# A streaming encoder layer on eight cores: the normalised rows of both RMSNorms transposed by the DMA instead of TensorE

## The chip, the cores and the metric

The kernel runs on all eight cores of one Trainium2 chip. Each core gets one request of 8192 frames of 1024 channels (`x`) and two short requests of 32 frames each (`xs`), and the same weights. No core talks to another. The metric is the time in microseconds of the slowest core. Each core has five engines that run in parallel, each through its own list of instructions in order: TensorE (PE), VectorE (DVE), ScalarE (ACT), GpSimd (POOL) and SyncE (SP), which here only issues DMAs.

## What is computed

One layer: RMSNorm, one projection to 2560 columns, two mixers (a windowed mean and a gated linear recurrence, HGRN2), an output projection with RMSNorm and residual, then RMSNorm, SwiGLU, RMSNorm and residual.

```python
def rmsnorm(x, g):
    xf = x.astype(jnp.float32)
    y = xf * lax.rsqrt(jnp.mean(xf * xf, axis=-1, keepdims=True) + EPS)
    return (y * g.astype(jnp.float32)).astype(x.dtype)

def layer(x, ...):
    h = rmsnorm(x, g_pre_mix)                      # norm 1
    z = h @ w_in                                   # 1024 -> 2560: u, q, f, i (v), g
    ...                                            # pooling mixer on u, HGRN2 on q, f, v, gate g
    y_mix = jnp.concatenate([y_pool.astype(x.dtype), y_hg], axis=-1) @ w_out
    x = x + rmsnorm(y_mix, g_post_mix)
    h2 = rmsnorm(x, g_pre_ffn)                     # norm 2
    f = (jax.nn.silu(h2 @ w_gate) * (h2 @ w_up)) @ w_down
    x = x + rmsnorm(f, g_post_ffn)
```

The change concerns `h` and `h2` alone: both are made with frames on the 128 partitions and are needed with channels on the partitions, as the operand of the next product, and each has a weight (`g_pre_mix`, `g_pre_ffn`) for every channel.

## The kernel before

The 8192 frames are cut in 16 tiles of 512 (t = 1 to 16), each tile in four pieces of 128 frames (j = 0 to 3); t = 0 is the pair of short requests. The stages of different tiles are interleaved in one list of items, `items`, which is made once, by `plan`, and which every engine walks from front to back, doing its own part of each item. So the list alone sets the order of work on each engine; an engine that waits holds up everything of its own that stands behind.

In the steady state, period p has two stages. In stage A (`plan_a`), TensorE runs the 44 products G and U (gate and up, eight matmuls each, L897) of tile p; between them stand the mixer items of tile p+1 and the first norm of tile p+2: N1S (sum of squares, ACT), N1R (root, POOL), N1C (ACT writes the normalised piece in bf16 to one of two buffers `xn`, L960), N1T. In stage B (`plan_b`), it runs F (output projection of tile p+1, eight groups of eight, L886), then D (down projection of tile p, L911) alternating with W (input projection of tile p+2, L774 and L780); between them stand FQ (DVE takes a finished pair of F banks out of PSUM, L1190), FR (residual, L1199) and the second norm of tile p+1: N2S, N2C (ACT writes `xn`, L1049), N2T.

N1T and N2T are the items that the change touches. TensorE turns the 128x1024 piece in `xn` with eight 128x128 transposes into one PSUM bank (L763). DVE then multiplies it by the norm's weight while it copies it to `actT` or `actF` (L1104). ACT may write the piece after next into the same `xn` as soon as the eight transposes are done (`free_xn`).

An F group needs its PSUM bank back: F of piece 2 uses the banks of piece 0 and waits for the DVE's FQ of piece 0. In the DVE's list the fourth N1T stands right ahead of that FQ.

The weights (24 blocks of up to 1 MB for a tile) are read again for every tile into four ring slots. SP issues each load (LR, L1373) when TensorE has finished with the block four before it, and walks the same item list; its waits go through L361. From tile 2 on SP issues only these loads, those of `x` (XL, L1385) and a few stores.

Of the kernel before, what the change touches and what calls it, by code (L numbers as in the profile page):

```python
# [10 lines left out]
ALU = mybir.AluOpType  # L11
# [4 lines left out]
NFC = DFF // 128  # L16
# [278 lines left out]
    return merge(main, side)  # L295


def block_of(it):
    if it[0] == "W":
        return (("win", WB[it[2]]), max(it[1], 1))  # L300
    if it[0] == "F":
        return (("wout", it[3]), max(it[1], 1))
    if it[0] in ("G", "U"):
        return (("wgu", it[2] // 2), max(it[1], 1))
    if it[0] == "D":
        return (("wdn", (it[2], it[3])), max(it[1], 1))
    return None
# [56 lines left out]
def build_program(NT=NT_FULL):  # L364
# [15 lines left out]
    def sem(name):  # L380
        return stack.enter_context(nc.semaphore(name))
# [37 lines left out]
    xn = [sb(f"xn{i}", [128, D], BF16) for i in range(2)]  # L419
# [66 lines left out]
    def no(*it):  # L486
        return where[it]
# [9 lines left out]
    for it in items:  # L497
        k = it[0]
        if k == "W":
            put(rotation["W"] % 3 if it[1] < 2 else (4, 7)[rotation["W"] % 2], it)  # L500
            rotation["W"] += 1
        elif k in ("G", "U"):
            put(rotation["GU"] % 3, it)
            rotation["GU"] += 1
        elif k == "O":
            put(3, it)
        elif k == "P":
            for c in pair_of(it[1], it[3]):
                put((4, 6, 7)[rotation["P"] % 3], (k, it[1], it[2], c))
                rotation["P"] += 1  # L510
        elif k in ("A", "E", "NK", "TL", "N1T"):
            put(5, it)
        elif k == "N2T":
            put(5 if it[1] == 2 else 5 + it[2] % 2, it)
        elif k == "F":
            put(2 * (it[2] % 2) + it[3], it)
        elif k == "D" and it[3] == 0:
            put(6 if it[1] == 0 else it[4], (k, it[1], it[2], it[4]))
        elif k == "WPT":
            put(0, it)  # L520
        elif k == "WF":
            for g in range(4):
                put(rotation["W"] % 3, (k, it[1], g))
                rotation["W"] += 1

    xn_of, xn_prev, on_xn = {}, {}, {}
    jk_prev, on_jk = {}, None
    nx = 0
    for it in items:
        if it[0] in ("N1C", "N2C"):  # L530
            xn_of[it] = nx % 2
            xn_prev[it] = on_xn.get(nx % 2)
            on_xn[nx % 2] = it
            nx += 1
        if it[0] in ("N1S", "N2S", "FQ", "OS", "DQ"):
            jk_prev[it] = on_jk
            on_jk = it
# [42 lines left out]
    st_y = [[sem(f"st_y{i}_{j}") for j in range(4)] for i in range(3)]  # L580
    ld_ring = [sem(f"ld_ring{i}") for i in range(NSLOT)]
    ld_cast = [sem(f"ld_cast{i}") for i in range(NSLOT)]
    st_ring = [sem(f"st_ring{i}") for i in range(NSLOT)]

    def x_of(t, j):
        return xs_sb[:, :] if t == 0 else xb[t % 3][:, j, :]
# [4 lines left out]
    def actT_of(t):  # L591
        return actT_s if t == 0 else actT_p[:, :, :]

    def actF_of(t):
        return aF_s[:, :, :] if t == 0 else actF_p[:, :, :]
# [40 lines left out]
    def bank16(key):  # L636
        return bank(key).bitcast(BF16)
# [79 lines left out]
    def tensor_program(h):  # L717
        q = Mono(h)
# [20 lines left out]
        for it in items:  # L739
# [6 lines left out]
            elif k == "WF":  # L746
# [3 lines left out]
                for g in range(4):  # L750
                    take(("WF", it[1], g))
                    h.matmul(bank(("WF", it[1], g)), wpT[:, g, :], wp_x[:, g, :], start=True, stop=True).then_inc(
                        S["fold_full"], 1)
            elif k in ("N1T", "N2T"):
                t, j = it[1], it[2]
                P = pt(t)
                a = "n1" if k == "N1T" else "n2"
# [157 lines left out]
    def scalar_program(h):  # L915
# [6 lines left out]

        def free_xn(it):
            prev = xn_prev[it]
            if prev is not None:
                a = "n1t_full" if prev[0] == "N1C" else "n2t_full"
                q.wait_ge(S[a], no(prev[0][0:2] + "T", prev[1], prev[2]))

# [140 lines left out]
    def vector_program(h):  # L1069
# [6 lines left out]
        for it in items:  # L1076
# [20 lines left out]
            elif k in ("N1T", "N2T"):  # L1097
# [1 line left out]
                P = pt(t)  # L1099
                a = "n1t" if k == "N1T" else "n2t"  # L1100
                dst = actT_of(t) if k == "N1T" else actF_of(t)
                q.wait_ge(S[a + "_full"], no(*it))
                g8 = gpre if k == "N1T" else gffn
                h.tensor_tensor(dst[:, :, j * 128:j * 128 + P],  # L1104
                                bank16(it).rearrange("p (c t) -> p c t", t=128)[:, :, 0:P],
                                g8.unsqueeze(2).to_broadcast([128, 8, P]), ALU.mult).then_inc(S[a + "_evac"], 1)
            elif k == "GA":
                t, hd = it[1], it[2]
                T = tk(t)
# [226 lines left out]
    def sync_program(h):  # L1336
        q = Mono(h)
        h.dma_start(out=xs_sb[:, :], in_=xs_d).then_inc(S["ld_xs"], 16)
        h.dma_start(out=stc[:, 0, 0:128], in_=cid_d).then_inc(S["ld_ident"], 16)
        h.dma_start(out=gpre, in_=gpre_d.rearrange("(k p) -> p k", p=128), allow_slow_non_contiguous=True).then_inc(  # L1340
            S["ld_ident"], 16)
        for j in range(4):
            h.dma_start(out=x_of(1, j), in_=x_d[j * 128:(j + 1) * 128, :]).then_inc(ld_x[1][j], 16)
        for dst, src in consts:
            h.dma_start(out=dst, in_=src, allow_slow_non_contiguous=True).then_inc(S["ld_const"], 16)  # L1345
        q.wait_ge(S["hist_zero"], 1)
        for c in range(2):
            h.dma_start(out=hist32[32 * c + 17:32 * c + 32, :], in_=cpool_d[c]).then_inc(S["ld_cpool"], 16)
            h.dma_start(out=S_s[c], in_=sh_d[c].rearrange("h k v -> k h v")).then_inc(S["ld_sh"], 16)
        h.dma_start(out=gpm_bc[:, :], in_=gpm_d.partition_broadcast(128)).then_inc(S["ld_gain"], 16)  # L1350
        h.dma_start(out=gpf_bc[:, :], in_=gpf_d.partition_broadcast(128)).then_inc(S["ld_gain"], 16)
        for it in items:
            k = it[0]
            if k == "ST":
                n = it[1]
                key = blocks[n][0]
                q.wait_ge(ld_cast[n % NSLOT], 16 * cast_no[n])
                if key[0] == "wout":
                    q.wait_ge(S["fold_evac"], 4 * no("WF", key[1]))
                dst, ne = scratch(key)  # L1360
                h.dma_start(out=dst, in_=ring[n % NSLOT][:, 0:ne]).then_inc(st_ring[n % NSLOT], 16)
            elif k == "LR":
                n = it[1]
                key = blocks[n][0]
                s = n % NSLOT
                s_, v_ = done_of(ends[n - NSLOT])
                q.wait_ge(s_, v_)
                if n - NSLOT in store_no:
                    q.wait_ge(st_ring[s], 16 * store_no[n - NSLOT])
                n0 = num[(key, 1)]  # L1370
                q.wait_ge(st_ring[n0 % NSLOT], 16 * store_no[n0])
                src, ne = scratch(key)
                h.dma_start(out=ring[s][:, 0:ne], in_=src).then_inc(ld_ring[s], 16)  # L1373
            elif k == "XL":
                t = it[1]
                for j in range(4):
                    if t == 2:
                        q.wait_ge(S["const_dve"], 3)
                    elif t == 3:
                        q.wait_ge(S["gq_dec"], no("GM", 1, 3))  # L1380
                        q.wait_ge(S["gb_nk"], no("GB", 1, 3))
                    else:
                        q.wait_ge(st_y[t % 3][j], 16 * x_turn(t - 3))
                    r0 = (t - 1) * TT + j * 128
                    h.dma_start(out=x_of(t, j), in_=x_d[r0:r0 + 128, :]).then_inc(ld_x[t % 3][j], 16)  # L1385
            elif k == "SO":
                c = it[2]
                q.wait_ge(S["s_mul"], no("S", 0, 0, c))
                h.dma_start(out=nhs_d[c].rearrange("h k v -> k h v"), in_=S_s[c]).then_inc(S["st_misc"], 16)
            elif k == "UO":  # L1390
                if it[1] == 0:
                    q.wait_ge(S["ufp_done"], 1)
                    for c in range(2):
                        h.dma_start(out=nps_d[c], in_=ufp[32 * c + 17:32 * c + 32, :]).then_inc(S["st_misc"], 16)
                else:
                    q.wait_ge(S["ufp_done"], 2)
                    h.dma_start(out=npp_d, in_=ufp[113:128, :]).then_inc(S["st_misc"], 16)
            elif k == "HO":
                q.wait_ge(S["s_mul"], count["S"])
                h.dma_start(out=nhp_d.rearrange("h k v -> k h v"), in_=S32[:, :, :]).then_inc(S["st_misc"], 16)  # L1400
        q.wait_ge(S["st_misc"], 96)
        q.wait_ge(S["st_ys"], 16)
        for t in range(max(NT - 2, 1), NT + 1):
            for j in range(4):
                q.wait_ge(st_y[t % 3][j], 16 * x_turn(t))
        for s in range(NSLOT):
            q.wait_ge(st_ring[s], 16 * store_cnt[s])
# [68 lines left out]
```

## Time and profile before

| | us |
|---|---|
| runs shown | 3586.93, 3506.47, 3033.01 (median 3506.47) |
| the profiled execution, own time | 3036.11 |
| its span, slowest core | 3034.6 (the eight cores: 3030.0 to 3034.6) |
| mean granted clock of TensorE, eight cores | 0.982 to 0.984 |
| PE busy | 2893.5 (95%) |
| DVE busy | 1574.5 (52%) |
| ACT busy | 1168.3 (38%) |
| POOL busy | 409.6 (13%) |

The span runs from the first to the last instruction of a core. A busy time is the time in which the engine had at least one instruction under way; matmuls overlap, so that one takes 0.38 us from its start to its end but the next starts after a little over half of that. The DMA engines moved 493.36 MB, a mean of 163 GB/s. Two of the three runs shown are some 15 to 18% longer than the profiled execution; all that follows is worked out against the profiled one.

### The profile page before, as it was taken

To read this page: it belongs to the slowest core of one execution; us is meant where nothing else is said; L and a number is where in the kernel's file an instruction comes from. 1 tells how busy PE (TensorE), PEld (TensorE's weight loads), DVE (VectorE), ACT (ScalarE), POOL (GpSimd) and SP (SyncE) were. 2 spreads that over 40 slices of the span, in tenths; PEclk is the share of its full clock that TensorE was granted. 3 is DMA by queue.
4 is the path that set the end of the run, shared out by engine and by line. 5 is a ranking of instruction groups with operands and counts; after the bars stand their busy time and mean duration, and the time that the engine had idled before them with its cause. 6 is when DMAs were issued, how large, how long until landed. Compare 5 with 4: busy or idle time off the path is not lost.

```text
span 3034.6 us, 49757 instructions; the slowest of 8 cores (3030.0 to 3034.6 us)
## 1 busy us (share of the span) xinstructions
PE 2893.5 (95%) x17200; PEld 1384.7 (46%) x17200; DVE 1574.5 (52%) x2154; ACT 1168.3 (38%) x2474; POOL 409.6 (13%) x736
## 2 busy tenths in 40 slices
PE   3688899999999999999999999999999999999997
PEld 2344444444444444444444444444444444444443
DVE  3534545555555555555555555555554555555422
ACT  2443424435243433434343343434334343433311
POOL 1222111111101111110111111010111111011100
PEclk9789899999999999999999999999999999999999
DMA  9579576453543535363453536345353634535342
GB/s 192 112 175 170 115 185 217 147 195 134 193 152 138 202 137 205 122 207 138 148 193 136 205 122 218 127 153 188 136 206 123 218 125 160 189 133 183 136 167 108
DMA packets 118249, 493.36 MB, mean 163 GB/s; under 512 B 13035, under 2 KB 51691, under 8 KB 72950
## 3 DMA queue, kind: packets, MB, share of 16 engines
q1 hardware_dynamic: 72790, 431.72, 41.6%
q0 software_dynamic: 45216, 58.46, 9.2%
q8 instruction: 144, 2.36, 0.3%
q14 instruction: 99, 0.81, 0.1%
HBM read 455.45 MB, written 59.34 MB: 170 GB/s over the span
## 4 chain that ended last, share of the span: by engine, by line
PE 91%; DVE 3%; DMA 2%; issue 2%; SPq 1%; ACT 1%; POOL 1%; DVEq 0%; POOLq 0%; ACTq 0%
PE psum L897 40%; PE psum L911 20%; PE psum L780 10%; PE psum L886 7%; PE psum L774 7%; PE psum L763 2%; PE psum L840 1%; DVE fb L1136 1%; SPq L1345 1%; PE psum L802 1%; PE psum L865 1%; DMA ring<-w_up 1%; DMA xb<-c_bands_s 1%; DMA ring<-w_down 1%; PE psum L827 0%
## 5 line engine op out<-in xcount | busy, mean ns | idle before, releaser
L897 PE MATMUL psum<-actF,ring 128*128 128x512 bf16 x5632 | 1297.9, 382 | 9.7 <-DVE fb L1233 3.8
L897 PEld LDWEIGHTS psum<-actF,ring 128*128 128x128 bf16 x5632 | 530.2, 98 | 600.8 <-issue 25.0
L911 PE MATMUL psum<-ring,hT 128*128 128x512 bf16 x2816 | 659.2, 379 | 1.0 <-DVE hT L1209 1.0
L1209 DVE TENSOR_TENSOR hT<-sgate,psum 128x512 bf16<-128x512 bf16 x352 | 242.0, 687 | 614.8 <-PE psum L897 566.7
L911 PEld LDWEIGHTS psum<-ring,hT 128*128 128x128 bf16 x2816 | 272.5, 98 | 320.6 <-issue 3.9
L1058 ACT ACTIVATE sgate<-psum 128x512 bf16<-128x512 f32 (+1 forms) x374 | 213.3, 570 | 401.1 <-PE psum L897 400.6
L780 PE MATMUL psum<-ring,actT 128*128 128x512 bf16 x1536 | 362.9, 380 | 1.7 <-DMA ring<-win_s 1.7
L1011 ACT ACTIVATE Sbf<-S 128x512 bf16<-128x512 f32 x256 | 160.4, 627 | 355.1 <-DVE S L1164 355.1
L774 PE MATMUL psum<-actT,ring 128*128 128x512 bf16 x1024 | 242.0, 380 | 0.0
L1251 POOL TENSOR_SCALAR stat<-stat 128x1 f32<-128x1 f32 (+2 forms) x212 | 48.2, 228 | 1419.5 <-ACT junk L1019 905.4
L780 PEld LDWEIGHTS psum<-ring,actT 128*128 128x128 bf16 x1536 | 149.7, 98 | 183.0 <-issue 5.1
L886 PE MATMUL psum<-ring,yT 128*128 128x512 bf16 x1024 | 224.1, 379 | 5.2 <-DVE hT L1209 3.3
L1136 DVE RECIPROCAL fb<-tE 128x512 f32<-128x512 f32 x60 | 200.9, 3348 | 5.5 <-DVE tE L1125 5.5
L1164 DVE TENSOR_TENSOR S<-S,dec 128x512 f32<-128x512 f32 x256 | 177.2, 692 | 26.7
L1161 DVE TENSOR_TENSOR S<-S,psum 128x512 f32<-128x512 f32 x256 | 174.0, 680 | 16.7 <-ACT Sbf L1011 16.6
L1253 POOL TENSOR_TENSOR stat<-stat,cst 128x1 f32<-128x1 f32 (+2 forms) x212 | 166.3, 785 | 31.4
L886 PEld LDWEIGHTS psum<-ring,yT 128*128 128x128 bf16 x1024 | 99.2, 98 | 123.7 <-issue 7.1
L774 PEld LDWEIGHTS psum<-actT,ring 128*128 128x128 bf16 x1024 | 99.9, 98 | 119.8 <-issue 1.4
L1104 DVE TENSOR_TENSOR actF<-psum,cst 128x1024 bf16<-128x1024 bf16 x64 | 78.3, 1224 | 129.2 <-PE psum L763 129.2
L1320 POOL TENSOR_TENSOR qf<-qf,tE 128x512 bf16<-128x512 bf16 x60 | 69.7, 1161 | 521.8 <-DVE tE L1125 521.8
L1190 DVE TENSOR_TENSOR fb<-psum,gpm_bc 128x1024 f32<-128x1024 f32 (+1 forms) x65 | 79.6, 1225 | 104.0 <-ACT junk L1035 104.0
L1066 ACT ACTIVATE junk<-psum 128x512 bf16<-128x512 f32 (+1 forms) x130 | 77.6, 597 | 140.8 <-PE psum L911 140.8
(160 smaller groups left out, 2321.2 us busy)
## 6 DMA issues: line engine op xcount, KB each, us to landing
ring<-wgu_s SPq DMA_DIRECT2D x165, 1024.0 KB, 5.4
ring<-win_s SPq DMA_DIRECT2D x75, 1024.0 KB, 6.7
ring<-wdn_s SPq DMA_DIRECT2D x60, 1024.0 KB, 5.0
xb<-x SPq DMA_DIRECT2D x64, 512.0 KB, 11.1
y<-xb POOLq DMA_DIRECT2D x64, 512.0 KB, 5.1
ring<-wout_s SPq DMA_DIRECT2D x30, 1024.0 KB, 4.9
ring<-wdn_s SPq DMA_DIRECT2D x30, 768.0 KB, 5.8
wgu_s<-ring SPq DMA_DIRECT2D x11, 1024.0 KB, 11.3
```

The costliest lines, as they stand in the source:

```text
L774: ins = h.matmul(bank(it)[:, 0:T], sv[:, kc, i * 128:(i + 1) * 128], aT[:, kc, 0:T], start=(kc == 0), stop=(kc == 7))
L780: ins = h.matmul(bank(it)[0:P, :], aT[:, kc, i * 128:i * 128 + P], sv[:, kc, :], start=(kc == 0), stop=(kc == 7))
L886: ins = h.matmul(bank(it)[0:P, :], yT_of(t)[:, kc, j * 128:j * 128 + P], sv[:, kc, :], start=(kc == 0), stop=(kc == 7))
L897: ins = h.matmul(bank(it)[:, 0:T], sv[:, 0 if k == "G" else 1, kc, lo:lo + 128], actF_of(t)[:, kc, 0:T], start=(kc == 0), stop=(kc == 7))
L911: ins = h.matmul(bank(key)[0:P, :], hT_of(t)[:, fc, j * 128:j * 128 + P], sv[:, f, :], start=(fc == 0), stop=(fc == NFC - 1))
L1011: h.activation(Sbf[g % 4][:, :, :], S32[:, :, :], AF.Copy).then_inc(S["s_bf"], 1)
L1058: h.activation(sgate[g % 2][:, 0:T], bank(it)[:, 0:T], AF.Silu).then_inc(S["g_evac"], 1)
L1136: h.reciprocal(tE2[:, 0:T], E1[:, 0:T]).then_inc(S["gb_rec"], 1)
L1161: h.tensor_tensor(Sx, Sx, bank(("P", t, j, c)).rearrange("p (h v) -> p h v", h=4), ALU.subtract).then_inc(S["s_sub"], 1)
L1164: h.tensor_tensor(Sx, Sx, dec_of(t)[:, :, cg:cg + 1].to_broadcast([128, 4, 128]), ALU.mult).then_inc(S["s_mul"], 1)
L1209: h.tensor_tensor(hT_of(t)[:, fc, 0:T], sgate[g % 2][:, 0:T], bank(it)[:, 0:T], ALU.mult).then_inc(S["u_hm"], 1)
L1253: h.tensor_tensor(stat_of(t)[0:P, out:out + n], stat_of(t)[0:P, e:e + n], mhalf[0:P, 0:n], ALU.pow).then_inc(osem, 1)
```

## The change

From tile 3 on, N1T and N2T leave TensorE. SP issues one DMA for each piece that reads the normalised rows from `xn` and writes them transposed straight to `actT` or `actF`; it first waits for ACT to have written the piece, and for the last reader of the old content of `actT` (the last W of the tile before) or `actF` (the last U of the tile before). The DVE waits for that DMA and multiplies by the weight in place, with the same shape as before. ACT may write a `xn` again when the DMA that reads it has landed. The items stay where they were in the list, and tiles 0, 1 and 2 stay as they were.

```diff
+def by_dma(it):
+    return it[0] in ("N1T", "N2T") and it[1] >= 3
...
-        elif k in ("A", "E", "NK", "TL", "N1T"):
+        elif k in ("A", "E", "NK", "TL") or (k == "N1T" and not by_dma(it)):
             put(5, it)
...
+        if by_dma(it):
+            slot = xn_of[(it[0][0:2] + "C",) + it[1:]]
+            tr_cnt[slot] += 1
+            tr_no[it] = (slot, tr_cnt[slot])
...
-            elif k in ("N1T", "N2T"):
+            elif k in ("N1T", "N2T") and not by_dma(it):
...
+            tr = (prev[0][0:2] + "T",) + prev[1:]
+            if by_dma(tr):
+                q.wait_ge(tr_xn[tr_no[tr][0]], 16 * tr_no[tr][1])
...
+                rows = dst[:, :, j * 128:j * 128 + P]
+                if by_dma(it):
+                    q.wait_ge(tr_xn[tr_no[it][0]], 16 * tr_no[it][1])
+                    src = rows
+                else:
+                    q.wait_ge(S[a + "_full"], no(*it))
+                    src = bank16(it).rearrange("p (c t) -> p c t", t=128)[:, :, 0:P]
+                h.tensor_tensor(rows, src, g8.unsqueeze(2).to_broadcast([128, 8, P]), ALU.mult).then_inc(S[a + "_evac"], 1)
...
+            elif by_dma(it):
+                t, j = it[1], it[2]
+                cst_it = (k[0:2] + "C", t, j)
+                q.wait_ge(S["n1_xn" if k == "N1T" else "n2_xn"], no(*cst_it))
+                if k == "N1T":
+                    q.wait_ge(S["wg_full"], no("W", t - 1, "g", 3))
+                else:
+                    q.wait_ge(S["u_full"], no("U", t - 1, NFC - 1))
+                dst = actT_of(t) if k == "N1T" else actF_of(t)
+                h.dma_start(out=dst[:, :, j * 128:(j + 1) * 128], in_=xn[xn_of[cst_it]][:, :], transpose=True).then_inc(
+                    tr_xn[tr_no[it][0]], 16)
```

How SP's list changes over one period of the steady state, from the weight loads of stage A to those of stage B. Before:

```order
L1373 DMA ring<-wgu_s 128x4096 [waits u_full] x7
L1373 DMA ring<-wout_s 128x4096 [waits u_full] x2
L1373 DMA ring<-wdn_s 128x4096 [waits u_full] x2
L1373 DMA ring<-win_s 128x4096 [waits f_full]
L1373 DMA ring<-wdn_s 128x3072 [waits f_full]
L1373 DMA ring<-win_s 128x4096 [waits d_full]
L1373 DMA ring<-wdn_s 128x4096 [waits d_full]
```

The same stretch of SP's list after the change:

```order
L1393 DMA ring<-wgu_s 128x4096 [waits u_full] x7
L1415 DMA_TRANSPOSE actT<-xn 128x8x128 [waits n1_xn]
L1393 DMA ring<-wout_s 128x4096 [waits u_full]
L1415 DMA_TRANSPOSE actT<-xn 128x8x128 [waits n1_xn]
L1393 DMA ring<-wout_s 128x4096 [waits u_full]
L1415 DMA_TRANSPOSE actT<-xn 128x8x128 [waits n1_xn]
L1393 DMA ring<-wdn_s 128x4096 [waits u_full] x2
L1415 DMA_TRANSPOSE actT<-xn 128x8x128 [waits n1_xn]
L1393 DMA ring<-win_s 128x4096 [waits f_full]
L1393 DMA ring<-wdn_s 128x3072 [waits f_full]
L1415 DMA_TRANSPOSE actF<-xn 128x8x128 [waits n2_xn]
L1393 DMA ring<-win_s 128x4096 [waits d_full]
L1415 DMA_TRANSPOSE actF<-xn 128x8x128 [waits n2_xn] x3
```

The first transpose of norm 1 now stands right behind the seventh of the wgu loads, the second and third each behind a load of wout_s, the fourth behind the second wdn_s load; of norm 2 the first stands behind two loads and the other three behind the next.

The DVE's list around the start of stage B, where the fourth N1T and the first FQ stand (names of semaphores behind "waits"). Before:

```order
L1104 TENSOR_TENSOR actT<-psum,cst 128x8x128 [waits n1t_full]
L1190 TENSOR_TENSOR fb<-psum,gpm_bc 128x1024 [waits f_sq,d_x]
L1199 SCALAR_TENSOR_TENSOR xb<-fb,stat,xb 128x1024 [waits f_evac,f_rstd]
L1190 TENSOR_TENSOR fb<-psum,gpm_bc 128x1024 [waits f_sq]
L1199 SCALAR_TENSOR_TENSOR xb<-fb,stat,xb 128x1024 [waits f_evac,f_rstd]
```

After the change:

```order
L1126 TENSOR_TENSOR actT<-actT,cst 128x8x128 [waits tr_xn1]
L1210 TENSOR_TENSOR fb<-psum,gpm_bc 128x1024 [waits f_sq,d_x]
L1219 SCALAR_TENSOR_TENSOR xb<-fb,stat,xb 128x1024 [waits f_evac,f_rstd]
L1210 TENSOR_TENSOR fb<-psum,gpm_bc 128x1024 [waits f_sq]
L1219 SCALAR_TENSOR_TENSOR xb<-fb,stat,xb 128x1024 [waits f_evac,f_rstd]
```

The order is the same; the first row now waits for a DMA (`tr_xn1`) where it waited for TensorE (`n1t_full`).

## Rows read from the trace of the kernel before

**Rows 1.** The page: busy time by engine, and the chain that ended last.

```profile
PE 2893.5 (95%) x17200; PEld 1384.7 (46%) x17200; DVE 1574.5 (52%) x2154; ACT 1168.3 (38%) x2474; POOL 409.6 (13%) x736
...
PE 91%; DVE 3%; DMA 2%; issue 2%; SPq 1%; ACT 1%; POOL 1%; DVEq 0%; POOLq 0%; ACTq 0%
```

**Rows 2.** Timeline of PE, 1055 to 1082: start, us, instructions [idle before].

```profile
1055.44 0.61 PE L763 MATMUL psum<-ident,xn 128*128 128x128 bf16 x8
1055.89 1.89 PE L897 MATMUL psum<-actF,ring 128*128 128x512 bf16 x8
...
1070.51 7.07 PE L897 MATMUL psum<-actF,ring 128*128 128x512 bf16 x32
...
1077.64 3.62 PE L897 MATMUL psum<-actF,ring 128*128 128x512 bf16 x16
1081.10 0.61 PE L763 MATMUL psum<-ident,xn 128*128 128x128 bf16 x8
1081.54 13.98 PE L886 MATMUL psum<-ring,yT 128*128 128x512 bf16 x64
```

**Rows 3.** Line L763 from 240 us on: min/median/max ns; idle before it.

```profile
L763 PE MATMUL psum<-ident,xn x928: 216/219/314, 303.2 to 2871.2; 128*128 128x128 bf16 x186
...
  issue: 6.5, 19
```

**Rows 4.** Timeline of SP's DMA issues, 1041 to 1103, from two answers.

```profile
1058.18 8.23 SPq L1373 DMA_DIRECT2D ring<-wout_s  x2
...
1081.34 0.32 SPq L1373 DMA_DIRECT2D ring<-wdn_s  x1
...
1102.95 0.32 SPq L1373 DMA_DIRECT2D ring<-win_s  x1
```

**Rows 5.** DMA issues near 1058, 1066, 1081.3 and 1103: us to landing.

```profile
ring<-wout_s SPq DMA_DIRECT2D x1, 1024.0 KB, 4.8
...
ring<-wout_s SPq DMA_DIRECT2D x1, 1024.0 KB, 5.5
...
ring<-wdn_s SPq DMA_DIRECT2D x1, 1024.0 KB, 4.9
...
ring<-win_s SPq DMA_DIRECT2D x1, 1024.0 KB, 6.4
```

**Rows 6.** Timeline of DVE at the start of stage B.

```profile
1082.04 1.22 DVE L1104 TENSOR_TENSOR actT<-psum,cst 128x1024 bf16<-128x1024 bf16 x1
1086.60 1.22 DVE L1190 TENSOR_TENSOR fb<-psum,gpm_bc 128x1024 f32<-128x1024 f32 x1 [3.34 <-ACT junk L1035]
...
1089.98 1.23 DVE L1190 TENSOR_TENSOR fb<-psum,gpm_bc 128x1024 f32<-128x1024 f32 x1 [0.70 <-ACT junk L1035]
```

**Rows 7.** DMA of the whole span: queues (packets, MB, share), one small load.

```profile
q1 hardware_dynamic: 72790, 431.72, 41.6%
q0 software_dynamic: 45216, 58.46, 9.2%
...
xs_sb<-xs SPq DMA_DIRECT2D x1, 256.0 KB, 3.5
```

**Rows 8.** Timeline of DVE around the second and third N1T.

```profile
1064.39 1.23 DVE L1104 TENSOR_TENSOR actT<-psum,cst 128x1024 bf16<-128x1024 bf16 x1 [0.25 <-PE psum L763]
...
1071.03 1.22 DVE L1104 TENSOR_TENSOR actT<-psum,cst 128x1024 bf16<-128x1024 bf16 x1
1074.31 0.69 DVE L1209 TENSOR_TENSOR hT<-sgate,psum 128x512 bf16<-128x512 bf16 x1 [2.06 <-PE psum L897]
```

**Rows 9.** Timelines behind the N2T: ACT, PE and DVE.

```profile
1107.36 1.14 ACT L1049 ACTIVATE xn<-xb,stat 128x1024 bf16<-128x1024 f32 x1
1110.77 0.60 ACT L967 ACTIVATE qf<-psum 128x512 bf16<-128x512 f32 x1 [2.27 <-PE psum L774]
...
1116.14 1.89 PE L774 MATMUL psum<-actT,ring 128*128 128x512 bf16 x8
...
1120.33 0.69 DVE L1225 TENSOR_TENSOR fb<-psum,gpf_bc 128x512 f32<-128x512 f32 x1 [7.88 <-ACT junk L1066]
```

More of the change, by code:

```diff
@@ L510, in build_program @@
                 rotation["P"] += 1
-        elif k in ("A", "E", "NK", "TL", "N1T"):
+        elif k in ("A", "E", "NK", "TL") or (k == "N1T" and not by_dma(it)):
             put(5, it)
-        elif k == "N2T":
+        elif k == "N2T" and not by_dma(it):
             put(5 if it[1] == 2 else 5 + it[2] % 2, it)
@@ L526, in build_program @@
     xn_of, xn_prev, on_xn = {}, {}, {}
+    tr_cnt, tr_no = [0, 0], {}
     jk_prev, on_jk = {}, None
@@ L582, in build_program @@
     ld_cast = [sem(f"ld_cast{i}") for i in range(NSLOT)]
+    tr_xn = [sem(f"tr_xn{i}") for i in range(2)]
     st_ring = [sem(f"st_ring{i}") for i in range(NSLOT)]
@@ L924, in free_xn @@
             prev = xn_prev[it]
-            if prev is not None:
+            if prev is None:
+                return
+            tr = (prev[0][0:2] + "T",) + prev[1:]
+            if by_dma(tr):
+                q.wait_ge(tr_xn[tr_no[tr][0]], 16 * tr_no[tr][1])
+            else:
                 a = "n1t_full" if prev[0] == "N1C" else "n2t_full"
@@ L1101, in vector_program @@
                 dst = actT_of(t) if k == "N1T" else actF_of(t)
-                q.wait_ge(S[a + "_full"], no(*it))
                 g8 = gpre if k == "N1T" else gffn
-                h.tensor_tensor(dst[:, :, j * 128:j * 128 + P],
-                                bank16(it).rearrange("p (c t) -> p c t", t=128)[:, :, 0:P],
-                                g8.unsqueeze(2).to_broadcast([128, 8, P]), ALU.mult).then_inc(S[a + "_evac"], 1)
+                rows = dst[:, :, j * 128:j * 128 + P]
[6 more added lines that the diff above has]
+                h.tensor_tensor(rows, src, g8.unsqueeze(2).to_broadcast([128, 8, P]), ALU.mult).then_inc(S[a + "_evac"], 1)
             elif k == "GA":
@@ L1385, in sync_program @@
                     h.dma_start(out=x_of(t, j), in_=x_d[r0:r0 + 128, :]).then_inc(ld_x[t % 3][j], 16)
+            elif by_dma(it):
[4 more added lines that the diff above has]
+                    q.wait_ge(S["wg_full"], no("W", t - 1, "g", 3))
+                else:
+                    q.wait_ge(S["u_full"], no("U", t - 1, NFC - 1))
+                dst = actT_of(t) if k == "N1T" else actF_of(t)
+                h.dma_start(out=dst[:, :, j * 128:(j + 1) * 128], in_=xn[xn_of[cst_it]][:, :], transpose=True).then_inc(
+                    tr_xn[tr_no[it][0]], 16)
             elif k == "SO":
```

## The prediction

> **What bounds the kernel now.** I read the page first, then TensorE's timeline over one period, then the lists of DVE and SP beside it. TensorE is busy 95% of the span and holds 91% of the chain that ended last [rows 1]. In the timeline of a steady period there is no idle time on it at all: a group of matmuls starts where the one before stops issuing [rows 2]. So whatever leaves TensorE's list shortens the run by its own length, and whatever makes TensorE wait lengthens it, one for one. The same timeline gives the price of what leaves. The eight transposes of a piece show 0.61 us from the first start to the last end, but the next group starts 0.45 us after them (1055.44 to 1055.89, 1081.10 to 1081.54) [rows 2]; that is what they take from TensorE. They hardly vary, 219 ns in the median each, and in the steady state TensorE is not held up ahead of them: the idle time put down to issue is 6.5 us in 19 cases, over everything from 240 us on [rows 3].
>
> **What is removed.** Tiles 3 to 16 are 14 tiles with four pieces and two norms each: 14 x 4 x 2 = 112 groups of eight, so 896 of TensorE's transposes. 112 x 0.45 = 50.4 us. That is the whole gain, 1.7% of the profiled time, and nothing in the change can give more on TensorE.
>
> **What stays.** The DVE still has one operation for each piece, 128x1024 bf16 with a broadcast weight. It reads SBUF where it read PSUM. The nearest row is the operation itself, 1.22 us [rows 6], and I leave it at that; its duration counts only where the DVE is late, below. The PSUM banks of the transposes are free, but no one waits for them.
>
> **What is added: the time of a transpose on the DMA.** The trace of before has none, so I bound it. It moves 256 KB. From below: q1 carries 431.72 MB in 41.6% of the span of the 16 engines, 342 GB/s while it works, and 262144 B at that rate are 0.8 us [rows 7]. From above: if each 128x128 block's row of 256 B is a piece of its own, there are 128 x 8 = 1024 of them; q0, the queue of the smaller packets, takes 0.092 x 16 x 3034.6 / 45216 = 0.099 us for one on one engine, so 1024 x 0.099 / 16 = 6.3 us [rows 7]. I take 1.5 us, nearer to the lower end, since source rows are 2 KB in one piece and both ends are in SBUF; both ends stay for the range. To this comes the start: the one load of 256 KB that stood almost alone needed 3.5 us from issue to landing [rows 7]. But the transpose is issued by SP right behind a 1 MB load on the same queue, and I take it to be served behind it: the start is then hidden by the load, and the transpose lands 1.5 us after the load does.
>
> The Trainium skill ("DMA: Bandwidth & Descriptors", section Latency and other measured facts) gives an effective 261 GB/s for a DMA transpose whose middle dimension is not contiguous; 256 KB would then be 1.0 us, an estimate from that page, and the forecast below 7 us lower. No row here shows a transpose.
>
> **Where the wait bites.** Take the fourth N1T. SP issues it behind the wdn_s load of 1081.34 [rows 4], which lands 4.9 us later, at 1086.2 [rows 5]. Landing of the transpose 1087.7. The DVE, which does this item at 1082.04 now [rows 6], stands until then; behind it in its list is FQ of piece 0. Multiply 1.22: 1088.9. FQ 1.22: 1090.2 (now it starts at 1086.60, when ACT has its sum) [rows 6]. TensorE's F of piece 2 needs the banks that FQ frees; it is the second half of the 64 matmuls that start at 1081.54 and last 13.98, so it starts at about 1088.5 [rows 2], and 1088.1 once the transposes ahead of it are gone. FQ ends at 1087.8 now: the slack is 0.7 us only. So TensorE waits 1090.2 - 1088.1 = 2.1 us, in each of 14 tiles: 29.4 us. FQ of piece 1 is needed 3.5 us later and starts behind the residual, about where it does now plus 1.5 us [rows 6]; no second wait.
>
> **Where it doesn't.** The second N1T: load at 1058.18, landing after 4.8 [rows 4, 5], transpose 1064.5; the DVE comes to it at 1064.39 [rows 8]. The third: the second of the two wout_s loads, issued 8.23 - 0.32 later, at 1066.1, landing after 5.5 [rows 4, 5], transpose at 1073.1, multiplied by 1074.3; the DVE came at 1071.03 and has its next work at 1074.31 [rows 8]. The first stands behind a wgu_s load with more time. N2T: the second of a tile is behind the load of 1102.95, which needs 6.4 us [rows 4, 5], lands at 1110.9; ACT then writes the fourth piece (1.14 us, now at 1107.36) ahead of the evacuation that it does at 1110.77 now, which TensorE needs at 1116.14 [rows 9]. The DVE has 7.88 us of idle ahead of 1120.33 [rows 9], which covers the last of the four. `xn` is held longer, until a landing instead of TensorE's last transpose: that is the same wait of ACT just priced. SP gets 112 more issues, some holding it until ACT has written; its loads are issued three blocks ahead (three times four groups; eight such groups take 13.98 us [rows 2]), so a few us late cost nothing. The DMA engines: 112 x 1.5 us are 168 us of 3034.6, 5.5 points on a share of 41.6% [rows 7]. Without this cover each us by which weight loads came late would count in full.
>
> **The sum.** 3036.1 - 50.4 + 29.4 = 3015 us, against the profiled execution's own 3036.1. The median of the runs shown is 3506.5, with two runs some 15 to 18% longer; runs so disturbed are left out where kernels are compared, so 3015 stands beside 3036 and 3033. At the lower end of the price (0.8 us) the wait is 1.4 us and the time 3005; the break-even, a wait of 3.6 us, is at a price of 3.0 us.
>
> **Rival 1, all hidden.** If the transpose isn't served behind the load but beside it, it lands 3.5 us after its issue at 1081.66, at 1085.2 [rows 7], is multiplied by 1086.4, and FQ starts at 1086.60 as now: 3036.1 - 50.4 = 2986 us. For it: two loads 1.7 us apart are under way together in places. Against: both are issued by SP on the same queue.
>
> **Rival 2, slower: the DVE behind slow transposes.** If a transpose takes the upper price of 6.3 us, the waits multiply. Fourth N1T: landing 1092.5, FQ done 1095.0, wait 6.9. Third: landing 1066.1 + 5.5 + 6.3 = 1077.9, multiplied 1079.1, the product of U due at 1074.31 ends at 1079.8; the group three further on needs that bank at 1077.6 [rows 2, 8]: 2.2. Second: landing 1069.3 where the DVE comes at 1064.39 [rows 8], 4.9 us late against 6.9 for the third; for it and for the first, which is alike, I put down 1 us each. N2T: second landing 1115.7, ACT's piece 1116.8, evacuation 1117.4 against 1116.14: 1.3 [rows 9]; the third and fourth follow one price apart, to 1128.2, and put the DVE 8 us behind at 1120.33 [rows 9], of which I count half, 4. Together 16 us a tile: 14 x 16 - 50.4 = +174, 3210 us. Slower by over 2% (3097) begins at 8 us a tile, a price of about 4.5 us. Against it: half the DMA engines' time is idle. For it: each source row is spread over all 128 partitions of the destination, so the writes may be in smaller pieces than any packet that I priced.
>
> A rule that speaks against the change: the Trainium skill ("VectorE: DVE Perf Modes", section The three transpose paths) puts a 128x128 bf16 transpose at 1309 ns on the DMA and 390 ns on TensorE. TensorE's eight take 0.45 us together here, so that part is not borne out for groups; eight on the DMA would be 10.5 us, an estimate from that page, and would make rival 2 worse.
>
> **Rival 3, in between.** A price of 3 to 4.5 us, or weight loads pushed late by the transposes: 3040 to 3097 us. That the change doesn't do what it says I set aside: TensorE's list has 896 fewer instructions.
>
> **How the numbers follow.** Forecast (3000 to 3040) 0.40, hidden 0.22, in between 0.10, slow 0.26, and 0.02 for more than the arithmetic allows. Faster by over 2% (below 2975) needs more than all transposes: 0.02. Within 2%, which is about what a measurement of this kernel can tell from no change: 0.72. Slower: 0.26. The range goes from 2983 (hidden) to 3215, which takes in half of the slow case and leaves out 0.15.
>
> **What would show it.** In the timeline after: no L763 group from tile 3 on, and its 0.45 us gone; an issue of each transpose within 0.4 us of the load ahead of it, its landing 1 to 2 us after that load's; the DVE's operation idle before it on the DMA, longest at the fourth N1T; and ahead of the F of piece 2 (L886's line) a TensorE idle of about 2 us that names the DVE's FQ, 14 times. A landing 5 us or more behind the load's, or idle ahead of U or W groups, would prove rival 2; no idle at F, rival 1. Weight loads landing late enough that TensorE waits for the ring would make all of them wrong.

## The result, and the profile after

The changed kernel takes 1.0063 times the time of the kernel before, 95% interval 1.004 to 1.0086: 0.6% slower, where 0.7% faster was forecast (3015 us). The execution profiled took 3052.3 us from the first to the last instruction on the slowest core, core 5; the same core took 3034.1 us before. Some executions of every kernel here are disturbed, with the cores of one die at a lower clock and longer; the comparisons leave them out, and where a profile fell on such an execution it is read below on a core of the other die.

The page after, busy time and the chain that ended last:

```profile
PE 2865.6 (94%) x16304; PEld 1338.2 (44%) x16304; DVE 1571.8 (51%) x2154; ACT 1166.9 (38%) x2474; POOL 415.8 (14%) x736
...
PE 85%; DMA 6%; DVE 3%; issue 2%; SPq 1%; ACT 1%; POOL 1%; DVEq 0%; POOLq 0%; ACTq 0%
PE psum L908 39%; PE psum L922 19%; PE psum L791 10%; PE psum L785 6%; PE psum L897 5%; DMA actT<-xn 4%; PE psum L851 1%; DVE fb L1156 1%; SPq L1365 1%; PE psum L813 1%; PE psum L876 1%; DMA ring<-w_up 1%; DMA xb<-c_bands_s 1%; DVE fb L1210 1%; PE psum L887 1%
...
L897 PE MATMUL psum<-ring,yT 128*128 128x512 bf16 x1024 | 244.5, 400 | 42.8 <-DVE fb L1210 35.8
```

TensorE has 896 instructions fewer than in [rows 1], and its share of the chain fell from 91% to 85%. What came in is DMA with 6%, most of it the transpose into `actT`, norm 1's. And the last row, F's group (L897 is L886 of before), is new in two ways: 42.8 us of idle ahead of it, 35.8 of them ended by the DVE's FQ, and a mean of 400 ns for a matmul. Before, the same group had 5.2 us of idle and 379 ns.

The waits after (who waited for what: us in total, times, longest):

```profile
DVE actF L1126 <- DMA actF<-xn: 155.9, 44, 6.1
...
DVE actT L1126 <- DMA actT<-xn: 122.3, 40, 7.9
ACT xn L1065 <- DMA actF<-xn: 85.4, 28, 5.0
...
PE psum L897 <- DVE fb L1210: 35.8, 13, 4.4
```

The DVE stood 278 us for transposes and ACT 85. What reached TensorE in the steady state is nearly all one of these waits, 13 times at F, 2.75 us in the mean; a wait in the last tile comes further down. Here is one of them, from the timeline of core 5, the counterpart of [rows 2, 4, 6] (start, us, engine, instructions [idle before]):

```profile
1085.44 7.07 PE L897 MATMUL psum<-ring,yT 128*128 128x512 bf16 x32
...
1086.09 1.22 SPq L1415 DMA_TRANSPOSE actT<-xn  x1
...
1094.31 1.23 DVE L1126 TENSOR_TENSOR actT<-actT,cst 128x1024 bf16<-128x1024 bf16 x1 [7.84 <-DMA actT<-xn]
...
1095.45 1.22 DVE L1210 TENSOR_TENSOR fb<-psum,gpm_bc 128x1024 f32<-128x1024 f32 x1
...
1096.81 9.91 PE L897 MATMUL psum<-ring,yT 128*128 128x512 bf16 x32 [4.30 <-DVE fb L1210]
```

The chain is the forecast one: transpose, multiply, FQ, F of piece 2. The size is not: 4.30 us here, where 2.1 was forecast. And the 32 matmuls after the wait take 9.91 us where the 32 before it take 7.07. The granted clock says why (a stretch; its length; busy time of the engines; PEclk, DMA share, GB/s):

```profile
1092.00:1096.00 4.00, 0.51 (x3) 0.01 (x1) 1.69 (x2) 1.12 (x2) 1.57 (x2) 0.97 0.09 19
1096.00:1098.00 2.00, 1.19 (x3) 0.44 (x4) 1.83 (x2) 0.00 (x0) 0.00 (x0) 0.50 0.00 0
...
1100.00:1102.00 2.00, 2.00 (x6) 0.72 (x5) 0.72 (x1) 0.00 (x0) 1.31 (x2) 0.50 0.00 0
1102.00:1104.00 2.00, 2.00 (x10) 0.81 (x9) 0.00 (x0) 0.58 (x1) 0.00 (x0) 0.85 0.00 0
1104.00:1106.00 2.00, 2.00 (x11) 0.94 (x10) 1.23 (x1) 2.00 (x4) 0.73 (x2) 1.00 0.00 0
```

From 1096 to 1102 TensorE is granted half its speed, 1.2 GHz instead of 2.4; it had been idle for four microseconds. Only in the course of 1102 to 1104 it comes back. 9.91 us instead of 7.07: 2.8 us are lost beside the wait itself. It is not so after every wait. Core 5 after 4.02 us, and core 1 after 2.55 us:

```profile
1276.26 8.75 PE L897 MATMUL psum<-ring,yT 128*128 128x512 bf16 x32 [4.02 <-DVE fb L1210]
```

```profile
555.41 7.07 PE L897 MATMUL psum<-ring,yT 128*128 128x512 bf16 x32 [2.55 <-DVE fb L1210]
```

8.75 and 7.07 us for the same work: a shorter stretch at half clock, and none. Of core 5's 13 waits the four between 4.0 and 4.4 us and the six between 2.2 and 2.8 us were each followed by a slow stretch, the three under 1.5 us never. On core 1 waits of about 2.5 us went both ways: none behind the 2.55 above, but 8.51 us for the 32 matmuls behind a wait of 2.52.

The account of core 5, 3034.1 to 3052.3 us (+18.2): 112 groups of transposes gone, -50.4; waits at F, +35.8; the DVE's product in front of F a little later in four tiles (waits of 1.01 us instead of 0.56), +1.8; a wait of 3.57 us in the last down projection, +3.6; the clock the rest. Its mean was 0.974 against 0.983, and 0.9% of 3050 us is 27 us (an estimate; F's matmuls alone grew from 224.1 to 244.5 us of busy time, which shows 20 of them). The sum is +17.8. TensorE's busy time gives the same without the mean clock: on core 5 it fell from 2889.9 to 2865.6 us, by 24.3 where 50.4 had left, so the matmuls that stayed took 26.1 us longer; and its idle time grew by 42.5 us, of which the three waits above are 41.2. Among the smaller ones the wait for the DVE's `yhg`, a mixer output that TensorE transposes, grew from 5.4 to 10.8 us, most of it before 400 us; others shrank.

### The profile page after: what moved, and what is told of

The parts are those of the page before. It is cut to its first block, busy times and chain, and to the rows that moved or that the text cites. A ratio compares the mean times of both kernels' runs of the same rounds, so it can differ in the third digit from the quotient of the medians.

```text
span 3052.3 us, 48009 instructions; the slowest of 8 cores (3036.9 to 3052.3 us)
## 1 busy us (share of the span) xinstructions
PE 2865.6 (94%) x16304; PEld 1338.2 (44%) x16304; DVE 1571.8 (51%) x2154; ACT 1166.9 (38%) x2474; POOL 415.8 (14%) x736
## 2 busy tenths in 40 slices
DMA packets 236515, 522.62 MB, mean 171 GB/s; under 512 B 131307, under 2 KB 169963, under 8 KB 191222
## 3 DMA queue, kind: packets, MB, share of 16 engines
q1 hardware_dynamic: 191062, 461.09, 49.2%
## 4 chain that ended last, share of the span: by engine, by line
PE 85%; DMA 6%; DVE 3%; issue 2%; SPq 1%; ACT 1%; POOL 1%; DVEq 0%; POOLq 0%; ACTq 0%
PE psum L908 39%; PE psum L922 19%; PE psum L791 10%; PE psum L785 6%; PE psum L897 5%; DMA actT<-xn 4%; PE psum L851 1%; DVE fb L1156 1%; SPq L1365 1%; PE psum L813 1%; PE psum L876 1%; DMA ring<-w_up 1%; DMA xb<-c_bands_s 1%; DVE fb L1210 1%; PE psum L887 1%
## 5 line engine op out<-in xcount | busy, mean ns | idle before, releaser
L897 PE MATMUL psum<-ring,yT 128*128 128x512 bf16 x1024 | 244.5, 400 | 42.8 <-DVE fb L1210 35.8
L1271 POOL TENSOR_SCALAR stat<-stat 128x1 f32<-128x1 f32 (+2 forms) x212 | 61.9, 292 | 1508.6 <-ACT junk L1035 906.4
L897 PEld LDWEIGHTS psum<-ring,yT 128*128 128x128 bf16 x1024 | 103.2, 102 | 181.5 <-issue 76.2
L1273 POOL TENSOR_TENSOR stat<-stat,cst 128x1 f32<-128x1 f32 (+2 forms) x212 | 158.8, 749 | 31.5
L1126 DVE TENSOR_TENSOR actF<-actF,cst 128x1024 bf16<-128x1024 bf16 x56 | 67.6, 1224 | 155.9 <-DMA actF<-xn 155.9
L1126 DVE TENSOR_TENSOR actT<-actT,cst 128x1024 bf16<-128x1024 bf16 x56 | 68.5, 1223 | 122.4 <-DMA actT<-xn 122.3
```

The lines of the kernel that those rows point to most:

```text
L897: ins = h.matmul(bank(it)[0:P, :], yT_of(t)[:, kc, j * 128:j * 128 + P], sv[:, kc, :], start=(kc == 0), stop=(kc == 7))
L1273: h.tensor_tensor(stat_of(t)[0:P, out:out + n], stat_of(t)[0:P, e:e + n], mhalf[0:P, 0:n], ALU.pow).then_inc(osem, 1)
```

## The experiments

Eight kernels; of their edits the lines that matter are shown, and ... stands for lines left out. Theory A: the loss is the one DVE wait at the fourth N1T, ahead of the first FQ. Rival B: transposes by DMA cost in many places, by traffic or held buffers. Theory C: the half clock follows from TensorE's idle time. The kernel before took 3034.8 us in the median beside each of the two groups (e1, e2, e7, e3; e4, e5, e6, e8).

**e1_fourth_back: one transpose of eight back on TensorE.**

```diff
-    return it[0] in ("N1T", "N2T") and it[1] >= 3
+    return it[0] in ("N1T", "N2T") and it[1] >= 3 and not (it[0] == "N1T" and it[2] == 3)
...
```

> The change, with only the fourth N1T of each tile (piece 3 of norm 1) back on TensorE; the other seven transposes of a tile stay on the DMA. Theory A (the whole loss is the DVE standing at the fourth N1T ahead of FQ of piece 0: TensorE idle 2 to 4 us in 13 tiles, and after it matmuls at half clock): 14 x 7 x 0.45 = 44 us less than before and no loss, 3036 - 44 = 2992 us, ratio to before 0.985 to 0.987, granted clock back at 0.982 to 0.984. Rival B (the transposes on the DMA cost in many places, by their traffic or by held buffers): no more than one eighth of the loss goes, ratio above 0.995 and a clock below 0.980.

One execution, 3002.9 us, 0.990 of before, without an interval; the eight cores 2990.2 to 3001.4 us with a clock of 0.981 to 0.983. No wait for FQ is left ahead of F in any tile, and all F stages take 13.98 us again. Undoing one eighth of the change takes away more than the whole loss (3052.3 to 3001.4 us on the slowest core): A, not B. It stays 11 us above the forecast; a wait of 4.35 us in the last down projection is part of that.

**e2_issue_early: the same transposes, issued earlier.** New items ND in the list, which only SP looks at; the DVE's items stay.

```diff
         for k, hs in enumerate((30, 34, 37, 43)):
             side.setdefault(hs * per, []).append(("N1T", t2, k))
+        for k, hs in enumerate((28, 31, 35, 39)):
+            side.setdefault(hs * per, []).append(("ND", t2, k))
...
```

> The change, with SP issuing the four transposes of norm 1 earlier in the list (slots 28, 31, 35, 39 of stage A where the DVE's multiplies stay at 30, 34, 37, 43). The fourth is then issued behind the weight load of about 1074 and lands at about 1081, before the DVE comes to it at 1082. Theory A: no wait at F, 3036 - 50 = 2986 us, ratio 0.983 to 0.986, clock 0.982 or more. Rival B (traffic): the time hardly changes, ratio 1.00 to 1.006.

Ratio 0.9884 (0.986 to 0.9907), profiled 2998.8 us, clock 0.980 to 0.982. On core 1 the fourth transpose goes out ahead of the second wdn_s load, behind the first:

```profile
1065.66 0.33 SPq L1395 DMA_DIRECT2D ring<-wdn_s  x1
1066.08 1.24 SPq L1420 DMA_TRANSPOSE actT<-xn  x1
1072.91 0.33 SPq L1395 DMA_DIRECT2D ring<-wdn_s  x1
```

The DVE comes to it without a wait, FQ starts when ACT has its sum, and F runs through:

```profile
1073.62 1.22 DVE L1128 TENSOR_TENSOR actT<-actT,cst 128x1024 bf16<-128x1024 bf16 x1
1077.73 1.23 DVE L1212 TENSOR_TENSOR fb<-psum,gpm_bc 128x1024 f32<-128x1024 f32 x1 [2.89 <-ACT junk L1053]
```

```profile
1072.67 13.98 PE L899 MATMUL psum<-ring,yT 128*128 128x512 bf16 x64
```

All 112 transposes and all their traffic are still on the DMA. So traffic isn't the cause, at 180 GB/s in the steady state. Of the 13 us that are left against the forecast 2986 us about half sits in the last tile (core 1):

```profile
2832.65 1.22 SPq L1420 DMA_TRANSPOSE actF<-xn  x1
...
2835.80 1.23 DVE L1128 TENSOR_TENSOR actF<-actF,cst 128x1024 bf16<-128x1024 bf16 x1 [4.92 <-DMA actF<-xn]
2836.95 2.48 DVE L1247 TENSOR_TENSOR fb<-psum,gpf_bc 128x512 f32<-128x512 f32 x4
2837.78 7.48 PE L924 MATMUL psum<-ring,hT 128*128 128x512 bf16 x22 [4.09 <-DVE fb L1247]
```

There no input projection of a next tile stands between the down projection's groups, TensorE comes sooner to the second half of it, and the DVE still waits for the last transpose of norm 2 (4.92 us): TensorE idles 4.09 us. The 88 matmuls behind it take 21.7 us, where 88 at the full clock take 19.2 (an estimate from 7.07 us for 32). The other half is spread over smaller waits.

**e7_multiply_later: the same issue, the DVE's multiply moved.** The transposes go out where the change put them; the DVE's multiply of the fourth piece moves behind the fourth FQ.

```diff
...
+    if withw:
+        side[9].insert(0, ("N1T", t2, 3))
...
```

> The change, with the transposes issued where they were, but the DVE's multiply of the fourth piece of norm 1 moved behind the fourth FQ in its list. Landing times stay as they are. Theory A (the DVE's order is what holds F up): F of piece 2 no longer waits, ratio 0.983 to 0.986 (2986 us), clock 0.982 or more. Rival B (traffic or late landing as such): ratio 1.00 to 1.006. Rival D: the wait only moves, to the first product W of the next tile, which needs the fourth piece: ratio 0.99 to 1.00 and idle time ahead of L785's group.

Ratio 0.9888 (0.9864 to 0.9911), profiled 3000.5 us, clock 0.980 to 0.982. The landing is as late as before, but the DVE does four FQs first and then finds the piece landed:

```profile
1081.63 1.22 DVE L1214 TENSOR_TENSOR fb<-psum,gpm_bc 128x1024 f32<-128x1024 f32 x1 [4.03 <-ACT junk L1055]
...
1093.13 1.22 DVE L1130 TENSOR_TENSOR actT<-actT,cst 128x1024 bf16<-128x1024 bf16 x1
```

The first W starts at 1099.03 with no idle ahead: the wait doesn't move there. Late landing as such costs nothing here; what costs is the work that stands behind it in the DVE's list. The time stays 14 us above the forecast; a wait of 3.03 us in the last down projection is part of that.

**e3_fill: dummy matmuls in the wait.**

```diff
+                if t >= 2 and t < NT and j == 2 and it[3] == 0:
+                    for kc in range(12):
+                        h.matmul(psum[:, 5, :], yT_of(t)[:, kc % 8, 0:128], sv[:, kc % 8, :], start=True, stop=True)
                 take(it)
```

> The change, with 12 dummy matmuls of 512 columns (2.6 us) on TensorE ahead of the F group that waits, into a free PSUM bank, in each tile; their result is not used. Theory A with its second half (the half clock follows from TensorE's idle time): the idle time is filled, what is left of it is under 2 us, the clock stays at 2.4 GHz; nothing is added but some 4 us in the tiles with a short wait: 3057 - 25 + 4 = 3036 us, ratio 0.998 to 1.001, clock above 0.981. Rival C (the half clock does not hang on the idle time, or costs nothing): ratio 1.006 or more, clock still 0.974 to 0.978.

Two executions, 3043.0 and 3042.1 us, against 3049.6 to 3057.1 for the change: 1.003 of before, without an interval. TensorE got 168 matmuls more, 36 us of work, and the kernel became some 10 us faster. The clock of the eight cores went from 0.974 to 0.978 up to 0.980 to 0.983. Core 1, the stage that has the 4.30 us wait on core 5 above:

```profile
1084.08 7.07 PE L900 MATMUL psum<-ring,yT 128*128 128x512 bf16 x32
1090.99 2.75 PE L897 MATMUL psum<-ring,yT 128*128 128x512 bf16 x12
1093.96 7.07 PE L900 MATMUL psum<-ring,yT 128*128 128x512 bf16 x32 [0.22 <-DVE fb L1213]
```

The 32 matmuls behind the filled gap take 7.07 us. It speaks for theory C as named above (the expectation's "Rival C" is its opposite). The time came out 6 us above my number (3036): the fill (some 36 us) and what was left of the waits (6.4) are some 43 us on core 1, where the change alone had 34.3 us of waits, so 8 us were added and not 4. Since a fill changes the waits too, the next pair takes the DMA out of the question.

**e4_late_dve and e5_late_dve_fill: the wait without any DMA transpose.** e4 is the kernel before, with the DVE made late ahead of the first FQ:

```diff
+                if 3 <= t < NT and j == 0:
+                    for dk in range(6):
+                        h.tensor_tensor(fb[0:P, c0:c0 + 2, :].rearrange("p a n -> p (a n)"), gpm_bc[0:P, :],
+                                        gpm_bc[0:P, :], ALU.mult).then_inc(S["dmy"], 1)
+                        q.wait_ge(S["dmy"], 6 * (t - 3) + dk + 1)
+                q.wait_ge(S["f_sq"], no(*it))
```

FQ's own wait for ACT (`f_sq`) stood ahead of these lines and now stands behind them.

> The kernel before, all transposes on TensorE, with six multiplies on the DVE (1.38 us each with the wait between them; their result is overwritten) ahead of FQ of piece 0 in tiles 3 to 15, so that FQ ends at about 1092.9 instead of 1087.8 on the scale of the trace before and F of piece 2 waits some 4.4 us in 13 tiles, without any DMA transpose. Theory C (a wait of TensorE of that length costs itself and then a stretch at half clock, about 3 us a tile): 3036 + 13 x (4.4 + 3.0) = 3132 us, ratio 1.028 to 1.036, granted clock below 0.972. Rival (the half clock comes with the DMA transposes, not with the wait): 3036 + 57 = 3093 us, ratio 1.017 to 1.020, clock 0.982.

e5 is e4 with dummy matmuls as in e3, 16 of them, in front of the group that waits; they first wait for the DVE to have done the fourth N1T of the next tile.

> As e4_late_dve, and TensorE runs 16 dummy matmuls of 512 columns (3.5 us, into a free PSUM bank, result not used) in front of the group that waits. The end of the wait is set by the DVE and stays where it is. Theory C: idle time only 1 us at a time, the clock stays up, 3036 + 57 = 3093 us, ratio 1.017 to 1.021, clock 0.981 or more: faster than e4_late_dve by some 39 us though it has 208 matmuls more. Rival (the clock doesn't follow the idle time): the same time as e4_late_dve.

e5: ratio 1.0173 (1.0153 to 1.0193), 3086 to 3087 us, clock 0.982 to 0.985. e4: one execution, 3111.3 us, 1.025 of before without an interval; clock 0.973 to 0.976. TensorE's wait at F in e4 (core 7), then in e5 (core 0):

```profile
PE psum L886 <- DVE fb L1195: 48.8, 13, 4.1
```

```profile
PE psum L890 <- DVE fb L1199: 4.8, 9, 0.7
```

And the clock in e4 while it waits and behind it:

```profile
1105.00:1109.00 4.00, 0.11 (x1) 0.13 (x2) 3.55 (x4) 1.11 (x2) 1.40 (x3) 1.00 0.01 2
1109.00:1113.00 4.00, 4.00 (x12) 1.42 (x11) 3.62 (x3) 1.15 (x2) 1.19 (x2) 0.57 0.00 0
1113.00:1118.00 5.00, 5.00 (x25) 2.29 (x24) 2.27 (x2) 3.39 (x6) 1.58 (x4) 1.00 0.00 0
```

A wait that the DVE alone makes, with no transpose on the DMA, is followed by the half clock (0.57 over 4 us, so 1.2 GHz for most of them). That leaves no room for the rival that the half clock comes with the DMA transposes. From one F stage to the next e4 takes 182.1 us, e5 180.2, the kernel before 176.2 (means of twelve). The wait of 3.97 us costs 4 of it (e5 has that much with TensorE busy in it), the half clock 1.9 more. So C holds here, with 1.9 us for a stretch and not the 3.0 that I had put down. The waits were shorter than planned (about 4.0 us in nine tiles and 3.25 in four, not 4.4), hence e4 below its forecast of 3132 us. The slow stretch doesn't grow with the wait: the 32 matmuls took 8.4 to 8.8 us behind the nine longer waits and 9.8 us behind the four shorter ones.

The Trainium skill ("TensorE: Matmul & The Clock Gate", section Why this matters for your kernels) warns of exactly this: idle gaps between bursts of matmuls in the middle of a kernel bring the clock down. The rows of e4 agree with it, 0.57 of full speed behind a gap of 3.97 us.

**e6_norm2_only: the change for norm 2 alone.**

```diff
-    return it[0] in ("N1T", "N2T") and it[1] >= 3
+    return it[0] == "N2T" and it[1] >= 3
```

> The change for norm 2 alone: N2T of tiles 3 to 16 on the DMA, N1T on TensorE as before. Theory A (the loss belongs to the fourth N1T; norm 2 waits only in the last tile, about 4 us and its clock): 3036 - 56 x 0.45 + 6 = 3017 us, ratio 0.991 to 0.996, clock 0.981 or more. Rival B: the transposes of norm 2 carry their share of the loss, ratio 1.000 to 1.004.

Ratio 0.9936 (0.9912 to 0.996), 3014.4 and 3015.2 us, clock 0.981 to 0.985: as A has it. No wait at F is left; what norm 2 costs is a wait of 4.2 us in the last tile. The loss at F came with norm 1.

**e8_early_last_back: the version that beats both.** e2, with norm 2 of the last tile on TensorE.

```diff
-    return it[0] in ("N1T", "N2T") and it[1] >= 3
+    return it[0] in ("N1T", "N2T") and it[1] >= 3 and (it[0] == "N1T" or it[1] < NT_FULL)
...
```

`NT_FULL` is 16, the last tile.

> The version that should beat both: transposes of norm 1 issued early as in e2_issue_early, and norm 2 of the last tile, behind which no input projection gives the DVE time, back on TensorE. Against e2_issue_early (2998.8) 1.8 us are given back on TensorE, the wait of 4.1 us at the last down projection goes, with the half clock behind it: 2994 us, ratio 0.985 to 0.988. Rival: no difference to e2_issue_early, 0.988 to 0.989.

Ratio 0.9871 (0.9854 to 0.9888), four executions of 2991.9 to 2997.6 us, clock 0.980 to 0.984. It is faster than before by 1.3%. Against e2 the difference (2994.7 to 2998.8 in the profiled executions) has the forecast size, but the intervals overlap; that it beats e2 is not shown.

## Why the prediction was wrong, step by step

**Right: the price of what leaves TensorE.** 0.45 us for a group, 50.4 in all. e6 took away half of them, 25.2 us, and came out 20 us faster, with the wait of 4.2 us left in the last tile.

**Right: the place.** Of all that waits for transposes now, the DVE at the fourth N1T with FQ behind it is what TensorE feels; e1, e2 and e7 each remove it in another way and each gains 1.0 to 1.2% on the kernel before. The other seven transposes of a tile were forecast to be free: the DVE waits for them (5.51 us at the first of norm 2 in that period) and ACT too (4.42 us), and TensorE doesn't. So it was in the steady state; the last tile comes below.

**Too small: the landing.** I put the transpose 1.5 us behind the load ahead of it and that load 4.9 us behind its issue. In the period of the timeline above:

```profile
ring<-wdn_s SPq DMA_DIRECT2D x1, 1024.0 KB, 6.1
```

```profile
actT<-xn SPq DMA_TRANSPOSE x1, 8.1
```

The load was issued at 1085.68 and landed at 1091.8, the transpose, issued at 1086.09, at 1094.2: 2.4 us behind, and the load itself 1.2 us later than in [rows 5]. In other periods less. Over all tiles the term "2.1 us in each of 14 tiles: 29.4" measured 35.8 in 13: 6 us more, though the first of the 14 turns had no wait at all. The price, too: the DMA engines' share puts a transpose at 2.1 us of all 16 (last section), where 1.5 was taken.

That the transpose is served behind the load, the assumption that set forecast against rival 1, is borne out. After the issue at 1086.09 no packet under 512 B moved before 1090; 424 of the transpose's some 1070 moved between 1090 and 1091, beside the last of the load's. Issue to landing is 5.9 to 8.1 us in this period, behind loads (3.0 to 8.2 between 400 and 2700 us, median 6.3), and in the last tile of e2, where the load ahead of it was issued 4 us before (2828.59) and was all but done:

```profile
actF<-xn SPq DMA_TRANSPOSE x1, 3.1
```

The upper price of 6.3 us and with it rival 2 are out: 3.1 us includes the start. The shortest distance between the two landings that I read is in e2: the load of 1065.66 landed after 5.7 us and the transpose of 1066.08 after 6.2, 0.9 us behind it. The 1309 ns that the Trainium skill ("VectorE: DVE Perf Modes", The three transpose paths) puts on a 128x128 block, taken eight times, 10.5 us, is out too. The Trainium skill's 261 GB/s ("DMA: Bandwidth & Descriptors", Latency and other measured facts), 1.0 us for this piece as an estimate, fits the distance of 0.9 us and not the 2.4 us.

**The step that failed: "whatever makes TensorE wait lengthens it, one for one".** It doesn't. A wait of TensorE was priced at its length, and the matmuls behind it at the 2.4 GHz of the steady state [rows 2]. In the trace after, the clock is at half for up to six microseconds behind a wait; F's matmuls alone take 20 us more over the run, all matmuls that stayed 26. With -50.4 and +35.8 the result would still have been 15 us faster, and 9 with the two smaller waits; the clock turned it. The trace of before could not price it in the steady state, since nothing waits there; but its end could have: core 5 waits 3.83 us until 2900.2, and in the stretch behind the wait the clock is 0.91.

```profile
2880.00:2900.00 20.00, 16.39 (x76) 7.24 (x74) 5.16 (x10) 2.75 (x8) 1.88 (x4) 1.00 0.48 159
2900.00:2920.00 20.00, 19.79 (x84) 8.65 (x85) 6.85 (x12) 2.98 (x5) 2.66 (x5) 0.91 0.64 242
```

**Missed: the last tile.** That the DVE's 7.88 us of idle [rows 9] cover norm 2 is true while a W group stands between the D groups. In the last tile there is none, and TensorE waited 3.57 us. I had read the cover in one period and not at the end of the list.

Left open: why two loads of the same size land after 4.9 and 6.1 us; why a transpose lands now 0.9 and now 2.4 us behind its load; and why waits of about 2.5 us were followed by the half clock in some tiles and not in others.

## What to carry to other kernels

Where an engine's own work is replaced by a wait for a transfer, look first at what stands behind that wait in the same engine's list; moving the issue four products of gate and up ahead, in front of one weight load, or the consumer behind four FQs, turned 0.6% slower into 1.1 to 1.2% faster, with the same work done. On a kernel that keeps TensorE at full speed, price each new wait of several microseconds at more than its length, since the matmuls behind it may run at half clock (1.4 to 3.0 us more for 32 of them here), and read that price from a place in the trace where such a wait exists (start, end, last tile). A cover read in the steady state must be checked in the first and the last tile too.

## What the runs showed of the hardware

A DMA transpose of 128x1024 bf16 from SBUF to SBUF lands 3.1 us after its issue where no fresh load stands ahead of it, and holds SP's issue for 1.22 us in most cases, up to 5.9. Filling TensorE's idle time with 168 useless matmuls made the kernel some 10 us faster (e3), and with 208 of them 25 us faster (e5 against e4). The number of packets under 512 B rose from 13035 to 131307, and from 400 us on TensorE waited no longer for weight loads (0.9 us on core 5, 3.1 before): the traffic of q1 takes 49.2% of the engines' span where it took 41.6% [rows 7], 7.6% of the span or some 230 us for 112 transposes, 2.1 us each (an estimate from the two shares).
